# A mixture-of-experts layer on one core: the prompt's expert values by one dense pass over the whole value table instead of row gathers

## The chip, the core and the metric

The kernel runs on one core of a Trainium2 chip: TensorE (PE, with its weight loads PEld), VectorE (DVE), ScalarE (ACT), GpSimd (POOL), the DMA queues of SyncE (SP), ACT and POOL, and 16 DMA engines between HBM and the on-chip memory. TensorE's granted clock has two levels, 1.2 and 2.4 GHz, which the profile gives as 0.5 and 1.0. The metric is the device time in microseconds (us) of one execution. Everything is in 32-bit floats.

## What is computed

One step of a one-layer decoder for 256 prompt tokens and 64 sample tokens (8 sequences of 8), model width 2048. After attention and a short convolution come the parts that the change is about:

```python
def peer_ffn(n, wq, sub_keys, u_tab, v_tab):       # n: tokens x 2048
    qh = (xc @ wq).reshape(T, 8, 2, 128)           # 8 heads, 2 half queries
    s = einsum("trhk,hnk->trhn", qh, sub_keys)     # 128 half keys a side
    sv, si = top_k(s, 16)
    cand = sv[:, :, 0, :, None] + sv[:, :, 1, None, :]
    cidx = si[:, :, 0, :, None] * 128 + si[:, :, 1, None, :]
    fv, fi = top_k(cand, 16)
    eidx = take_along_axis(cidx, fi)               # 8 x 16 = 128 experts a token
    g = softmax(fv)
    act = gelu(einsum("td,trkd->trk", xc, u_tab[eidx]))
    return einsum("trk,trkd->td", g * act, v_tab[eidx])
h = h + peer_ffn(rmsnorm(h), ...)
y = h + sigmoid(rmsnorm(h) @ w_gate) * (p @ w_ple)
```

`u_tab` (keys) and `v_tab` (values) have 16384 rows of 2048 floats each, 134 MB a table. An expert's number is 128 i + j from its two half keys i and j. Each token uses 128 of the 16384 rows of each table.

## The kernel before

The program is written for each engine by hand: the order of the instructions in an engine's block is its order in time, and semaphores tie the engines together. Buffers are slices of one `arena`; PSUM is eight tensors `bank`.

From its start to about 538 us the kernel computes the input projection (the helper at L1747, 128x512 products), the compressed keys and the first half of the queries. From then on an outer loop of 80 **steps** runs through DVE, ACT, PE and POOL alike. A step `k` handles 4 picks each for 32 tokens: `i, s = divmod(k, 8)` gives the sub-block `i` of 32 tokens (8 prompt sub-blocks, then 2 of the samples) and the place in it. The 128 partitions of a gathered tile hold 32 tokens times 4 pick groups.

- POOL (L657 to L675) issues per step four indirect DMAs of key rows (`u_row[j]`, L669) and four of value rows (`v_row[j]`, L674); each brings 128 rows of 8 KB, 1 MB. Each waits until its one buffer has been used in the step before. POOL runs through them in order: 4 keys, 4 values, and so on.
- DVE (`group`, L1521) does four dot products of a gathered key tile with the replicated token rows (L1530), waits for ACT's gelu (L986), multiplies by the softmax weights (L1537) and spreads the four columns of weights to four 128x32 matrices `diag` (L1539).
- PE (`weighted_tile`, L2171 to L2183) multiplies each 128x32 `diag` by the value tile, four products of 512 columns for one gathered tile, each of which writes another 32 partitions of one PSUM bank.

```python
for q in range(4):
    ins = pe.matmul(bank[i % 2][32 * q:32 * q + 32, :], diag[:, k % 2, j, :], v_row[j][:, 512 * q:512 * q + 512],
                    start=(s == 0 and j == 0), stop=(s == SSTEP - 1 and j == 3))
```

- At a sub-block's end ACT copies the bank out (`acc_out`, L998) and DVE adds it to `h` (`add_peer`, L1554).

Steps 0 to 31 also carry other work, in program order between the steps' own: the late input projections (steps 0 to 6, `late_quarter`, L2197), attention (steps 8 to 16), the output projection (17 to 20, `project_b`, L2108 and L2112) and the second half of the queries (23 to 26, `queries_b`, L2131). Step k of sub-blocks 0 to 7 also holds a part of the choice of experts for the next sub-block (`pick`, from L1448 on). Steps 64 to 79 (the samples' own) carry the prompt's gate: `hT_out`, 32 quarters of `prompt_gate` (L2306, four 128x512 products each) in steps 67 to 79, `gate_sigmoid` (L981) and `prompt_y` (L1567). What follows step 79 is the gate of the samples (L2342).

SP loads weights in its own order. Its three-deep or four-deep rings (`fill_b`, `ple_load`, `gate_w`) refill when PE has used a slot.

## Time and profile before

| | |
|---|---|
| median of 3 runs | 2518.28 us (2516.59 to 2526.69) |
| profiled execution | span 2524.0 us; no separate time of it is listed, its span lies inside the range of the three runs |
| instructions | 21534 |
| busy share of the span | PE 67%, PEld 36%, DVE 46%, ACT 13%, POOL 36% |
| DMA | 908.75 MB, mean 360 GB/s; indirect gathers 671.13 MB |
| mean granted TensorE clock | 0.786 |

A span runs from the first instruction to the last. A wide product of 32-bit floats appears in PE's rows as two matmul records, so a count there is twice the count in the code. Busy time of PE is modelled, since matmuls are pipelined; the distance between pieces of the chain is the better measure of their pace. The chain is followed back from the last instruction to what released it.

### The profile page before, as it was taken

The page shows a single profiled execution, that of the slowest core. Times are in us where ns is not written, and L with a number is a line of the kernel's source. Part 1 is how long each engine was busy: PE and PEld are TensorE (multiplying, and loading weights), DVE is VectorE, ACT ScalarE, POOL GpSimd, SP SyncE. Part 2 cuts the span into 40 slices and gives each one's busy share as a digit, 9 for nine tenths or more (in the row PEclk, how much of TensorE's full clock was granted, in tenths as well). Part 3 has the DMA queues.
Part 4 walks back from the last instruction along what each step waited for, and adds up shares of the span by engine and source line. Part 5 has one row for each costly group of instructions (what it writes and reads, how often), then busy time and mean ns, then how long its engine had stood idle before and what let it go on. Part 6 is the DMA issues. An engine that isn't in the chain of part 4 may idle for free.

```text
span 2524.0 us, 21534 instructions
## 1 busy us (share of the span) xinstructions
PE 1685.6 (67%) x8372; PEld 917.0 (36%) x8372; DVE 1161.0 (46%) x2146; ACT 320.3 (13%) x705; POOL 913.2 (36%) x644
## 2 busy tenths in 40 slices
PE   8999989997997649688788332233333223577778
PEld 3445665696775337433376000000000000122224
DVE  2010322134455763544533666565565765644433
ACT  0000221010002322200200100101001012101002
POOL 0000000012234443422533556565666665645440
PEclk9998997998998776599699666656666665778799
DMA  9943483779999997999999999999999999999998
GB/s 358 333 164 123 125 315 107 268 254 411 366 399 375 369 379 301 391 382 373 400 411 360 418 418 422 421 421 421 422 421 421 421 421 418 402 416 416 416 415 325
DMA packets 215844, 908.75 MB, mean 360 GB/s; under 512 B 17350, under 2 KB 40879, under 8 KB 131808
## 3 DMA queue, kind: packets, MB, share of 16 engines
q0 software_dynamic: 92160, 671.13, 64.4%
q1 hardware_dynamic: 123126, 235.36, 26.3%
q8 instruction: 65, 1.06, 0.2%
q10 hardware_dynamic: 458, 0.91, 0.1%
q14 instruction: 35, 0.29, 0.0%
HBM read 895.31 MB, written 14.53 MB: 360 GB/s over the span
## 4 chain that ended last, share of the span: by engine, by line
DMA 48%; PE 40%; DVE 4%; POOL 3%; issue 3%; ACT 2%; SPq 0%; ACTq 0%; DVEq 0%; PEldq 0%; POOLq 0%
DMA arena<-in_peer_v,arena 31%; PE bank L1747 9%; PE bank L2182 5%; DMA arena<-in_w_in 5%; PE bank L2197 5%; DMA arena<-in_peer_u,arena 4%; DMA arena<-in_peer_wq 3%; DMA arena<-in_w_out 3%; PE bank L1821 3%; PE bank L1958 2%; PE bank L1934 2%; PE bank L2306 2%; PE bank L2131 2%; POOL arena L669 2%; PE bank L2108 1%
## 5 line engine op out<-in xcount | busy, mean ns | idle before, releaser
L1530 DVE CUSTOM_DVE_ANT_0 arena<-arena 128x2048 f32<-128x2048 f32 x320 | 730.7, 2292 | 581.5 <-DMA arena<-in_peer_u,arena 578.1
L2182 PE MATMUL bank<-arena 128*32 128x512 f32 x2560 | 459.9, 823 | 672.7 <-DVE arena L1539 539.1
L669 POOL DMA_INDIRECT arena<-in_peer_u,arena x320 | 561.2, 1754 | 860.6 <-DVEq L1509 566.4
L674 POOL DMA_INDIRECT arena<-in_peer_v,arena x320 | 351.7, 1099 | 689.6 <-PE bank L2182 663.2
L2182 PEld LDWEIGHTS bank<-arena 128*32 128x32 f32 x2560 | 67.1, 127 | 1003.7 <-DVE arena L1539 522.6
L1747 PE MATMUL bank<-arena 128*128 128x512 f32 (+2 forms) x544 | 216.3, 558 | 5.4 <-PE bank L1747 4.1
L2197 PE MATMUL bank<-arena 128*128 128x192 f32 x1024 | 189.9, 348 | 24.4 <-DMA arena<-in_w_in 23.2
L2197 PEld LDWEIGHTS bank<-arena 128*128 128x128 f32 x1024 | 181.5, 205 | 45.6 <-DMA arena<-in_w_in 28.5
L1747 PEld LDWEIGHTS bank<-arena 128*128 128x128 f32 (+1 forms) x544 | 101.4, 208 | 116.7 <-issue 116.4
L2306 PE MATMUL bank<-arena 128*128 128x512 f32 x256 | 125.6, 650 | 0.0
L986 ACT ACTIVATE arena<-arena 128x4 f32<-128x4 f32 x80 | 16.8, 210 | 849.6 <-DVE arena L1530 849.4
L2131 PE MATMUL bank<-arena 128*128 128x192 f32 x512 | 98.5, 356 | 14.2 <-DMA arena<-in_peer_wq 14.1
L1537 DVE TENSOR_TENSOR arena<-arena 128x4 f32<-128x4 f32 x80 | 13.1, 163 | 201.8 <-ACT arena L986 200.9
L2131 PEld LDWEIGHTS bank<-arena 128*128 128x128 f32 x512 | 93.9, 210 | 29.6 <-DMA arena<-in_peer_wq 15.0
L2306 PEld LDWEIGHTS bank<-arena 128*128 128x128 f32 x256 | 53.1, 211 | 78.7 <-issue 78.7
L2108 PE MATMUL bank<-arena 128*128 128x512 f32 x128 | 69.1, 690 | 17.0 <-DMA arena<-in_w_out 16.2
L1821 PE MATMUL bank<-arena 128*128 128x285 f32 x256 | 63.4, 410 | 1.3 <-DVE arena L1200 0.8
L1958 PE MATMUL bank<-arena 128*128 128x128 f32 x512 | 58.4, 276 | 1.8 <-PE bank L1958 0.9
L1934 PE MATMUL bank<-arena 128*128 128x512 f32 x128 | 58.9, 614 | 0.6
L1958 PEld LDWEIGHTS bank<-arena 128*128 128x128 f32 x512 | 57.5, 192 | 2.7 <-issue 1.4
L1448 DVE MAX8 arena<-arena 128x8 f32<-128x128 f32 (+1 forms) x120 | 32.5, 325 | 52.3 <-ACT arena L855 50.5
L1821 PEld LDWEIGHTS bank<-arena 128*128 128x128 f32 x256 | 49.4, 194 | 14.6 <-DVE arena L1200 0.8
(270 smaller groups left out, 1490.5 us busy)
## 6 DMA issues: line engine op xcount, KB each, us to landing
arena<-in_w_in SPq DMA_DIRECT2D x22, 2048.0 KB, 9.4
arena<-in_w_in SPq DMA_DIRECT2D x32, 1024.0 KB, 14.6
arena<-in_w_out SPq DMA_DIRECT2D x8, 2048.0 KB, 9.7
arena<-in_peer_wq SPq DMA_DIRECT2D x8, 2048.0 KB, 8.1
arena<-in_w_out SPq DMA_DIRECT2D x16, 1024.0 KB, 16.3
arena<-in_peer_wq SPq DMA_DIRECT2D x16, 1024.0 KB, 23.0
arena<-in_ple_gate SPq DMA_DIRECT2D x32, 512.0 KB, 15.4
arena<-in_ple_gate SPq DMA_DIRECT2D x6, 2048.0 KB, 13.3
```

The costliest lines, as they stand in the source:

```text
L669: pool.indirect_dma_start(u_row[j], None, I["peer_u"][0], bass.IndirectOffsetOnAxis(idx[:, i, c + j:c + j + 1], 0)).then_inc(u_in[j], 16)
L674: pool.indirect_dma_start(v_row[j], None, I["peer_v"][0], bass.IndirectOffsetOnAxis(idx[:, i, c + j:c + j + 1], 0)).then_inc(v_in[j], 16)
L1530: dve.tensor_tensor_reduce(out=u_row[j], in0=u_row[j], in1=rep_of(i), scale=1.0, scalar=0.0, op0=ALU.mult, op1=ALU.add, accum_out=a4[:, pa ...
L1747: ins = pe.matmul(bank[3 * par + t][0:ROWS[t], 0:width], xT[:, 8 * half + k, 128 * t:128 * t + ROWS[t]], ring[slot][:, k, 0:width], start= ...
L1821: ins = pe.matmul(bank[hb][:, 0:(SEQS + 1) * NWIN], w1[:, m, hb * 128:hb * 128 + 128], view, start=(m == 0), stop=(m == BLK - 1))
L1934: ins = pe.matmul(bank[4 * part + n - N_OUT][:, :], xT_a[:, 8 * (1 - part) + k, :], ring[slot][:, k, :], start=(k == 0), stop=(k == 7))
L1958: ins = pe.matmul(bank[4 * ((n + 1) % 2) + sub][:, 0:128], ring[slot][:, k, 128 * sub:128 * sub + 128], nT_a[:, 8 * half + k, :], start=(h ...
L2108: pe.matmul(bank[4 + 2 * (blk % 2)][:, :], out_T(4 * q + k, 1), ring_b[ring_of(f)][:, k, :], start=(q == 0 and k == 0), stop=(q == 3 and k ...
L2131: ins = pe.matmul(bank[4 + sub][:, 0:192], ring_b[ring_of(f)][:, k, 128 * sub:128 * sub + 128], nT_b[:, 4 * q + k, :], start=(q == 0 and k ...
L2182: ins = pe.matmul(bank[i % 2][32 * q:32 * q + 32, :], diag[:, k % 2, j, :], v_row[j][:, 512 * q:512 * q + 512], start=(s == 0 and j == 0), ...
L2197: ins = pe.matmul(bank[4 + x][:, 0:192], ring_c[f % 3][:, k, 128 * x:128 * x + 128], xn_T[:, 4 * q + k, :], start=(q == 0 and k == 0), sto ...
L2306: ins = pe.matmul(bank[4 + t][:, :], hT[:, 2 * part + k, 128 * t:128 * t + 128], gate_w[gate_slot(q)][:, k, :], start=(part == 0 and k == ...
```

## The change

For the 64 steps of the prompt (`LAST = DSUBS * SSTEP = 64`) the value rows are no longer gathered and the `diag` matrices no longer built. In their place:

1. The gelu is taken once for a sub-block (32 columns, `a32`), and DVE turns the 32x32 blocks of weights so that picks lie on partitions (`turn_weights`).
2. In **batches** of 4 tokens (64 in all, one a step from step 8 on, the last 8 together in step 64) ACT makes a one-hot matrix of each pick's half key i (`hot_rows`: four Squares of 128x128 and a Relu of 128x512), DVE one of its half key j times its weight (`hot_columns`: four 128x128 operations), and PE multiplies them (`spread_picks`: four 128x128 products), which gives each token's weights of all 16384 experts. ACT copies them out (`spread_copy`) and writes them to HBM, 2 MB for a sub-block.
3. After that comes one dense pass over the value table (`dense_group`): 32 groups of 32 products of 128x128 weights by 512 columns, placed between the value tiles of the samples' steps 65 to 74. SP loads the table's rows in 1 MB pieces into four buffers (`dense_rows`, 128 pieces), and the weights in 16 chunks of 1 MB (`dense_weights`), which ACT puts in order (`dense_turn`). DVE adds each finished bank to `h` (`dense_out`, 128 of them).
4. The prompt's gate moves behind the dense pass, into steps 75 to 79: `h_turns` and `hT_out` in step 75, eight quarters of `prompt_gate` in each of steps 75 to 78, two banks instead of one set.
5. `weighted_tile` is issued for steps 64 to 79 alone. `project_b` and `queries_b` no longer hold tiles between their quarters; the batch of the step comes behind them.

Semaphores are merged and renamed (`rb_in` to `ring4_in`, `rc_in` to `ring3_in`, `w1_in` to `half_in`).

```diff
+DSUBS = 8
-    LAST = 8 * SSTEP
+    LAST = DSUBS * SSTEP
+    DENSE0, GATE0 = 1, 11
+    def groups_at(i, j):
+        n, slots = 4 * (i - DENSE0) + j, 4 * (GATE0 - DENSE0)
+        if not 0 <= n < slots:
+            return range(0)
+        return range(n * GROUPS // slots, (n + 1) * GROUPS // slots)
+    def batches_at(k):
+        if k < SSTEP or k > LAST:
+            return range(0)
+        return range(k - SSTEP, k - SSTEP + 1) if k < LAST else range(BATCHES - 8, BATCHES)
...
SP
+        def dense_weights(c):
+            for t in range(2):
+                if c:
+                    sp.wait_ge(dense_set, 2 * c + t - 1)
+                sp.dma_start(dense_in[t].rearrange("p s j t -> p s (j t)"),
+                             w_dram.rearrange("s i n -> i s n")[:, 4 * t:4 * t + 4, 256 * c:256 * c + 256])                  .then_inc(half_in[t], 16)
+        def dense_rows(n):
+            c, half, pair = n // 8, n // 4 % 2, n % 4
+            if n >= 4:
+                sp.wait_ge(dense_used, n - 3)
+            j0 = 8 * c + 2 * pair
+            sp.dma_start(dense_v[n % 4], v_rows[:, j0:j0 + 2, 1024 * half:1024 * half + 1024]).then_inc(ring4_in[n % 4], 16)
+        sp.wait_ge(spread_out, 16 * (DSUBS - 1))
+        sp.wait_ge(spread_last, 16)
...
POOL
+            if k < LAST:
+                continue
             for j in range(4):
-                if k:
-                    pool.wait_ge(v_used, 4 * (k - 1) + j + 1)
+                if k > LAST:
+                    pool.wait_ge(v_used, 4 * (k - LAST - 1) + j + 1)
+                else:
+                    pool.wait_ge(spread_mm, BATCHES - 8)
+                    pool.wait_ge(spread_out, 16 * (DSUBS - 1))
...
ACT
+        def hot_rows(n):
...
+            for x in range(4):
+                ins = act.activation(rows[:, x, :], key_iota, ACT.Square, scale=-1.0,
+                                     bias=pick_i[:, i % 4, t0 + x:t0 + x + 1])
+            ins.then_inc(squared, 1)
+            act.wait_ge(squared, n + 1)
+            act.activation(rows, rows, ACT.Relu, scale=-1.0, bias=1.0).then_inc(hot_i_ready, 1)
...
DVE
+        def hot_columns(n):
...
+            for x in range(4):
+                ins = dve.tensor_scalar(hot_j[place][:, par, x, :], key_iota, pick_j[:, i % 4, t0 + x:t0 + x + 1],
+                                        wT[:, i % 2, t0 + x:t0 + x + 1], ALU.is_equal, ALU.mult)
+            ins.then_inc(hot_j_ready, 1)
+        def behind_dot(i, j):
+            if i == 0 and j == 0:
+                turn_weights(DSUBS - 1)
+                for n in batches_at(LAST):
+                    hot_columns(n)
+            for g in groups_at(i - 1, j):
+                dense_out(g)
...
             if between:
                 between()
-            if k >= 2:
-                dve.wait_ge(v_used, 4 * (k - 1))
-            dve.wait_ge(gelu_done, k + 1)
-            dve.tensor_tensor(w4[:, par, :], w4[:, par, :], wgt[:, i, c:c + 4], ALU.mult).then_inc(weighed, 1)
+            if k < LAST:
+                return
...
-        extra = {2: lambda: (gate_rms(), hT_out(0)), 3: lambda: hT_out(1),
-                 6: lambda: prompt_y(0), 9: lambda: prompt_y(1), 12: lambda: prompt_y(2), 15: lambda: prompt_y(3)}
+        extra = {GATE0: lambda: (hT_out(), gate_rms()), GATE0 + 1: lambda: prompt_y(0), GATE0 + 2: lambda: prompt_y(1),
+                 GATE0 + 3: lambda: prompt_y(2), GATE0 + 4: lambda: prompt_y(3)}
...
PE
+        def dense_group(g):
+            c, half = divmod(g, 2)
...
+            for pair in range(4):
+                n = 4 * g + pair
+                pe.wait_ge(ring4_in[n % 4], dense_v_count(n))
+                for x in range(4):
+                    t, q = divmod(x, 2)
+                    if pair == 0 and 4 * g + x >= 6:
+                        pe.wait_ge(dense_ev, 4 * g + x - 5)
+                    for j in range(2):
+                        ins = pe.matmul(dense_bank(g, x)[:, :], dense_w[c % 2][:, 2 * pair + j, t].rearrange("p s t -> p (s t)"),
+                                        dense_v[n % 4][:, j, 512 * q:512 * q + 512],
+                                        start=(pair == 0 and j == 0), stop=(pair == 3 and j == 1))
...
         for i in range(2 * SSTEP):
+            if i == GATE0:
+                h_turns()
...
-            weighted_rows(LAST + i)
...
+            for j in range(4):
+                for g in groups_at(i, j):
+                    dense_group(g)
+                weighted_tile(LAST + i, j)
+                if GATE0 <= i < GATE0 + 4:
+                    for q in range(2):
+                        prompt_gate(8 * (i - GATE0) + 2 * j + q)
```

How instructions move shows best at three places. GpSimd, whole program, before: keys (L669) and values (L674) take turns from step 0 on.

```order
L669 DMA arena<-in_peer_u,arena 128x2048 [waits idx_ready,mm_done]
L669 DMA arena<-in_peer_u,arena 128x2048 x3
L674 DMA arena<-in_peer_v,arena 128x2048 x4
L669 DMA arena<-in_peer_u,arena 128x2048 [waits u_used] x4
L674 DMA arena<-in_peer_v,arena 128x2048 [waits v_used] x4
L669 DMA arena<-in_peer_u,arena 128x2048 [waits u_used] x4
L674 DMA arena<-in_peer_v,arena 128x2048 [waits v_used] x4
```

The change (L752 keys, L762 values): the same stretch, and the place where step 64 begins.

```order
L752 DMA arena<-in_peer_u,arena 128x2048 [waits idx_ready,mm_done]
L752 DMA arena<-in_peer_u,arena 128x2048 x3
L752 DMA arena<-in_peer_u,arena 128x2048 [waits u_used] x28
...
L752 DMA arena<-in_peer_u,arena 128x2048 [waits u_used,idx_ready]
L752 DMA arena<-in_peer_u,arena 128x2048 [waits u_used] x3
L762 DMA arena<-in_peer_v,arena 128x2048 [waits spread_out,spread_mm] x4
L752 DMA arena<-in_peer_u,arena 128x2048 [waits u_used] x4
L762 DMA arena<-in_peer_v,arena 128x2048 [waits v_used] x4
```

The first 64 steps hold keys alone, and the first value rows wait for the spread weights (`spread_out`, `spread_mm`).

VectorE, one step between 28 and 63, before: four dots (L1530, each with the instruction that reads its sum), the weights and `diag`.

```order
L1530 ISA arena<-arena 128x2048 [waits u_in0,dve_step]
L1530 ISA arena 128x1
L1530 ISA arena<-arena 128x2048 [waits u_in1]
L1530 ISA arena 128x1
L1530 ISA arena<-arena 128x2048 [waits u_in2]
L1530 ISA arena 128x1
L1530 ISA arena<-arena 128x2048 [waits u_in3]
L1530 ISA arena 128x1
L1537 TENSOR_TENSOR arena<-arena 128x4 [waits gelu_done,v_used]
L1539 TENSOR_TENSOR arena<-arena 128x128 [waits weighed]
```

The change, such a step (L1721 dots, L1687 `hot_columns`):

```order
L1721 ISA arena<-arena 128x2048 [waits u_in0,dve_step]
L1721 ISA arena 128x1
L1721 ISA arena<-arena 128x2048 [waits u_in1]
L1721 ISA arena 128x1
L1721 ISA arena<-arena 128x2048 [waits u_in2]
L1721 ISA arena 128x1
L1721 ISA arena<-arena 128x2048 [waits u_in3]
L1721 ISA arena 128x1
L1687 TENSOR_SCALAR arena<-arena 128x128 [waits spread_mm]
L1687 TENSOR_SCALAR arena<-arena 128x128 x3
```

The wait for gelu in each step is gone; four 128x128 operations have come in behind the dots.

TensorE, steps 64 to 68, before: L2182 are the tiles of the steps (16 products of 32 weight columns a step), L2331 the turning of `h`, L2297 and L2306 the prompt's gate.

```order
L2182 MATMUL bank<-arena 32x512 x512
L2331 MATMUL bank<-arena 128x128 x16
L2182 MATMUL bank<-arena 32x512 x16
L2331 MATMUL bank<-arena 128x128 x16
L2182 MATMUL bank<-arena 32x512 x16
L2297 MATMUL bank<-arena 128x512 x4
L2306 MATMUL bank<-arena 128x512 x8
L2182 MATMUL bank<-arena 32x512 x16
L2306 MATMUL bank<-arena 128x512 x8
```

The change, from step 64 to the second dense group, and where the pass ends (L2374 the same tile, L2530 `dense_group`, L2545 `h_turns`, L2508 the gate):

```order
L2374 MATMUL bank<-arena 32x512 x20
L2530 MATMUL bank<-arena 128x512 x32
L2374 MATMUL bank<-arena 32x512 x4
L2530 MATMUL bank<-arena 128x512 x32
L2374 MATMUL bank<-arena 32x512 x4
...
L2530 MATMUL bank<-arena 128x512 x32
L2374 MATMUL bank<-arena 32x512 x4
L2545 MATMUL bank<-arena 128x128 x32
L2374 MATMUL bank<-arena 32x512 x4
L2508 MATMUL bank<-arena 128x512 x8
L2374 MATMUL bank<-arena 32x512 x4
```

One tile of the samples is now followed by a group of 32 products with 128 weight columns; in the whole program there are 1024 of them, and 1024 of the narrow ones are gone.

## Rows read from the trace of the kernel before

**Rows 1.** Page: TensorE busy share, granted clock and DMA share in 40 slices of the span.

```profile
PE   8999989997997649688788332233333223577778
PEclk9998997998998776599699666656666665778799
DMA  9943483779999997999999999999999999999998
```

**Rows 2.** Page: the chain that ended last, shares by line.

```profile
DMA arena<-in_peer_v,arena 31%; PE bank L1747 9%; PE bank L2182 5%; DMA arena<-in_w_in 5%; PE bank L2197 5%; DMA arena<-in_peer_u,arena 4%; DMA arena<-in_peer_wq 3%; DMA arena<-in_w_out 3%; PE bank L1821 3%; PE bank L1958 2%; PE bank L1934 2%; PE bank L2306 2%; PE bank L2131 2%; POOL arena L669 2%; PE bank L2108 1%
```

**Rows 3.** Windows by stage: busy us (instructions) of PE, PEld, DVE, ACT, POOL; clock, DMA, GB/s.

```profile
538.00:799.00 261.00, 228.53 (x1320) 195.02 (x1324) 120.80 (x262) 22.68 (x92) 72.48 (x64) 0.93 0.95 372
799.00:1034.00 235.00, 155.66 (x977) 108.89 (x981) 147.51 (x365) 74.05 (x182) 108.45 (x75) 0.71 0.92 359
1034.00:1252.00 218.00, 173.85 (x763) 78.31 (x767) 106.53 (x190) 21.58 (x52) 75.88 (x57) 0.79 0.98 383
1252.00:1375.00 123.00, 108.76 (x660) 90.65 (x664) 43.24 (x43) 10.16 (x27) 33.83 (x29) 0.91 0.98 390
1375.00:2102.00 727.00, 229.97 (x1310) 31.96 (x1306) 448.05 (x762) 71.79 (x95) 436.02 (x292) 0.63 1.01 420
2102.00:2477.00 375.00, 252.27 (x852) 79.74 (x848) 182.17 (x207) 40.67 (x59) 186.30 (x125) 0.77 1.01 414
2477.00:2524.00 47.00, 36.48 (x304) 22.85 (x296) 12.95 (x24) 10.12 (x19) 0.00 (x0) 0.92 0.81 292
```

**Rows 4.** The same windows, line L1539 alone: its count is the steps in the stretch.

```profile
538.00:799.00 261.00, 2.33 (x8) 0.93 0.95 372
...
1375.00:2102.00 727.00, 10.49 (x36) 0.63 1.01 420
2102.00:2477.00 375.00, 4.66 (x16) 0.77 1.01 414
```

**Rows 5.** Chain in order of time: start us, us, what; a steady step, a warm tile.

```profile
1103.04 1.00 PE bank L2182 x8
...
1548.81 17.96 DMA arena<-in_peer_v,arena
```

**Rows 6.** VectorE groups by form: xcount | busy us, mean ns | idle before, releasers.

```profile
L1530 DVE CUSTOM_DVE_ANT_0 arena<-arena 128x2048 f32<-128x2048 f32 x320 | 730.7, 2292 | 581.5 <-DMA arena<-in_peer_u,arena 578.1 <-DVE arena L1280 0.4 <-DVE arena L1632 0.3
...
L1554 DVE TENSOR_TENSOR arena<-arena 32x2048 f32<-32x2048 f32 x9 | 20.5, 2280 | 0.2
...
L1567 DVE TENSOR_TENSOR arena<-arena,bank 128x512 f32<-128x512 f32 x8 | 5.1, 682 | 20.2 <-ACT arena L981 20.2
...
L1280 DVE TENSOR_SCALAR arena<-arena 128x128 f32<-128x128 f32 x16 | 3.8, 279 | 0.0
```

**Rows 7.** Timeline near 1555 us: GpSimd issues one key gather.

```profile
1555.29 2.18 POOL L669 DMA_INDIRECT arena<-in_peer_u,arena  x1 [0.30 <-issue]
```

**Rows 8.** Chain in order of time, before the front end and in it.

```profile
906.79 36.51 DMA arena<-in_state_win
...
1068.93 19.65 DMA arena<-in_w_out
...
1226.03 22.64 DMA arena<-in_peer_u,arena
```

**Rows 9.** TensorE groups by form: the prompt gate.

```profile
L2306 PE MATMUL bank<-arena 128*128 128x512 f32 x256 | 125.6, 650 | 0.0
```

**Rows 10.** Chain in order of time: 16 full-width products at a time.

```profile
86.71 14.01 PE bank L1747 x32
...
2388.82 14.76 PE bank L2306 x32
```

**Rows 11.** ScalarE groups by form.

```profile
L866 ACT ACTIVATE arena<-bank 128x512 f32<-128x512 f32 x16 | 9.4, 598 | 24.5 <-PE bank L2022 24.5
...
L1053 ACT ACTIVATE arena<-arena 128x128 f32<-128x128 f32 x8 | 2.4, 294 | 8.0 <-DVEq L1634 8.0
```

**Rows 12.** Line L669 (key gathers), DMA to landing.

```profile
DMA to landing us min/median/max: 6.1/16.5/23.1
```

More of the change, by code:

```diff
@@ L330, in ring_of, with dense_v_count, gate_count, dense_w_count @@
         return f % 3 if f < 16 else f % 4
+    def dense_v_count(n):
+        return 16 * (sum(ring_of(f) == n % 4 for f in range(32)) + n // 4 + 1)
+    def gate_count(q):
+        if q >= 29:
+            return 16 * 3
+        return 16 * ((11, 11, 10, 0, 0)[q % GW] + q // GW + 1)
+    def dense_w_count(c):
+        return 16 * (2 + c + 1)
     def ring_count(f):
@@ new lines, in spread_copy @@
+        def spread_copy(n):
+            i, t0 = n // 8, 4 * (n % 8)
+            act.wait_ge(spread_mm, n + 1)
+            if n % 8 == 0 and 0 < i < DSUBS - 1:
+                act.wait_ge(spread_out, 16 * i)
+            act.activation(spread[batch_place(n)[0]][:, :, t0:t0 + 4],
+                           batch_bank(n)[:, :].rearrange("p (t j) -> p j t", t=4), ACT.Copy).then_inc(spread_ev, 1)
+            if n % 8 == 7:
+                act.wait_ge(spread_ev, n + 1)
+                act.dma_start(w_dram[i], spread[batch_place(n)[0]].rearrange("p j t -> p (j t)"))                   .then_inc(spread_out if i < DSUBS - 1 else spread_last, 16)
@@ new lines, in step_batches, with dense_turn @@
+        def step_batches(k):
+            for n in batches_at(k):
+                hot_rows(n)
+                if n:
+                    spread_copy(n - 1)
+            if k == LAST:
+                spread_copy(BATCHES - 1)
+        def dense_turn(c):
+            if c >= 2:
+                act.wait_ge(dense_used, 8 * (c - 1))
+            for t in range(2):
+                act.wait_ge(half_in[t], dense_w_count(c))
+                act.activation(dense_w[c % 2][:, :, t], dense_in[t].rearrange("p s j t -> p j s t"), ACT.Copy).then_inc(dense_set, 1)
@@ L2176, in weighted_tile @@
             if j == 0:
[L2177 to L2180 removed]
+                pe.wait_ge(diag_ready, k - LAST + 1)
+            pe.wait_ge(v_in[j], 16 * (k - LAST + 1))
             for q in range(4):
@@ L2242, in _, with spread_picks @@
             late_quarter(0, q)
+        def spread_picks(n):
+            place, par = batch_place(n)
+            pe.wait_ge(hot_i_ready, n + 1)
+            pe.wait_ge(hot_j_ready, n + 1)
+            if n >= 2:
+                pe.wait_ge(spread_ev, n - 1)
+            for x in range(4):
+                ins = pe.matmul(batch_bank(n)[:, NKEY * x:NKEY * x + NKEY], hot_i[place][:, par, x, :], hot_j[place][:, par, x, :],
+                                start=True, stop=True)
+            ins.then_inc(spread_mm, 1)
         for k in range(EARLY):
@@ L2288, in prompt_gate @@
             blk, part = divmod(q, 8)
-            if part == 0:
-                if blk == 0:
-                    pe.wait_ge(hT_ev, 4)
-                else:
+            if blk == 0:
+                pe.wait_ge(hT_ev[part % 2], part // 2 + 1)
+            elif part == 0 and blk >= 2:
+                pe.wait_ge(y_ready, blk - 1)
+            if part == 7:
+                if blk:
                     pe.wait_ge(y_ready, blk)
```

303 lines of the change are left out of this document (187 added, 116 removed).

## The prediction

> **What bounds the kernel now.** I read the slices first. TensorE is busy to 80 or 90% in the first half and to 30% in slices 22 to 34, where the DMA engines stand at 90% or more and the clock falls to 0.6 [rows 1]. The chain names the owner: 31% of the span is value rows in flight [rows 2]. Cut at the borders of the work, it reads so [rows 3]: a stretch of late projections (538 to 799), two of attention and output projection (to 1252), one of queries (to 1375), then 36 steps with nothing else (1375 to 2102), the samples' 16 steps with the prompt's gate (to 2477) and 47 us of the samples' gate. In the 36 steps [rows 4] the DMA share is 1.01 at 420 GB/s, and a step takes 727 / 36 = 20.2 us, eight gathers of 1.05 MB at that rate. DVE is busy for 448 of those 727 us, PE for 230. A link of the chain there is one flight of value rows, 18 us [rows 5]. So the long stretch is bound by bytes, and the change takes half of a step's bytes away there. What it puts behind is bound by something else.
>
> **Steps 0 to 7 (261 us before).** PE carries the stretch: 228.5 us of products, 28 tiles of about 1.0 us among them [rows 3, 5]. Without the tiles it has 200 us, plus some waits for projection weights, which share the DMA with half the gathers. I take 228. Ends: 205 and 250.
>
> **Steps 8 to 27 (235 + 218 + 123 = 576 us).** 80 tiles leave PE's order: -80 at 1.0 us each, more where the clock was low. Waits for loads shrink, because they queued behind eight gathers: half of the 36.5 us for the samples' window, half of the 22.6 us for keys, and some 25 of the four waits like the 19.7 us one for output weights [rows 8], -55 in all. Added: in each step PE stands until ACT and DVE have made the batch's matrices behind the step's own work, and then runs four small products. ACT needs 4 x 0.294 + 0.598 us [rows 11], DVE 4 x 0.279 us [rows 6]; part of it is hidden, 1.2 us a step stays, +24. That gives 465. The floor is PE's own work, 438 - 80 = 358 us, plus 24; the ceiling, if only the tiles go, 520. So step 27 ends at 538 + 228 + 465 = 1231 instead of 1375.
>
> **Steps 28 to 63 (727 us).** Bytes: four gathers at 420 GB/s are 10 us a step, and 0.6 us for the spread weights. GpSimd issues a key gather in 2.18 + 0.30 us [rows 7], 9.9 us a step. DVE has the most: 448 us, less 10.5 for the diagonals [rows 4], less five additions of 2.28, plus 36 x 4 x 0.279 = 40 for the one-hot columns [rows 6], = 466. With 0.5 us a step for waits between engines I get 484, 13.4 us a step, and DVE becomes the bound. ACT (2.4 us a batch with the 0.598 us copy) and PE hide under it; if that cover went, they would still fit in 10 us. Ends: 440 (waits vanish and choices overlap) and 560 (four buffers do not hide a flight; below). Step 63 ends at 1231 + 484 = 1715 instead of 2102: 387 us gained, of which the next part spends more than all.
>
> **From step 63 to the first dense group: 60 us.** The last eight batches wait for step 63's gelu. ACT makes and copies them in 8 x 2.4 = 19 us, then 2 MB go to HBM, 1 MB comes back and is put in order, about 45 to 50 us after step 63. Meanwhile value gathers of step 64 stand on GpSimd until sub-block 6 is written, and the keys of step 65 stand behind them on that queue; DVE does eight batches of columns (9 us) between its first and second dot of step 64. Step 65's first tile stands ahead of the first dense group on PE, and its diagonal comes two rounds of flight and four dots later, at about 60 us. Ends: 45 and 90.
>
> **The dense pass.** 1024 products of 128x128 by 512. The input projection shows this shape with new weights for each: 32 records, which are 16 products, in 14.0 us [rows 10]; that it is two records a product shows at the gate, 128 products in the code and 256 records [rows 9]. So 0.876 us each, 897 us. They replace 1024 narrow products that came four abreast at 1.0 us a tile, 256 us, and lay under DMA. With 40 tiles of the samples (40 us) and 15 us of waits at the two places in which a tile has no group ahead of it and behind ACT's copy of a sub-block: 952 us. Evictions (128 x 0.68 us on DVE [rows 6]) and ACT's ordering hide beneath. Bytes hide too: 134 + 17 MB and ten steps of 8.4 MB are 235 MB, 560 us at 420 GB/s. The clock should stay at the upper of its two levels, as wherever PE shows a 9 in the first slices [rows 1]. Ends: 925 and 1010.
>
> **The gate and the end.** Turning `h`, its roots and the diagonal of step 75: 17 us. Then 128 gate products and 20 of the embedding at 0.876 are 130 us, no longer beneath gathers; 16 tiles 16 us; and before each of steps 76 to 78 PE stands while ACT does two sigmoids and DVE four operations of 0.68 us [rows 6], about 8.5 us each with a colder clock behind it, 25. Together 188. The before trace has 14.8 us for 16 gate products in the open [rows 10]. The samples' gate stays: 47 us from the last diagonal [rows 3], 50 with the last sigmoid. Ends for both: 215 and 280.
>
> **Sum.** 1715 + 60 + 952 + 188 + 50 = 2965 for a span that is 2524.0 now, 5.7 us above the median of the runs; so +441 us on 2518, **about 2959 us**. The gathers saved 387 us of cover, and the tail costs 1250 us where it cost 422.
>
> **A rule against the rows.** The 14.0 us above is 0.44 us a record. The Trainium skill, page "TensorE: Matmul & The Clock Gate", section "Back-to-back issue gap", gives a stream of weight loads and products about 131 ns for 512 columns; at two records a product the pass would by that estimate take 268 us and the kernel 2330. The row decides.
>
> **Rivals.**
> 1. *The dense pass starves* (0.09). Four buffers, each used for 8 x 0.876 = 7.0 us, so a piece must land within some 21 us. Gathers with eight in flight landed in 6.1 to 23.1 us, median 16.5 [rows 12]. Always 23.1 us would be (23.1 + 7.0) / 4 = 7.5 us a piece, +66: 3025; twice that gap, 3090. Against it: half the load of before. The table's rows are read at a pitch of 1 MiB a partition, which no row here shows. The Trainium skill, page "DMA: Bandwidth & Descriptors", section "Latency and other measured facts", has copies slow at large powers of two, 207 of 214 GB/s at 512 KiB and 164 at 2 MiB; by that estimate a quarter at most is lost, which would still hide.
> 2. *Key steps are bound by flight* (0.09). If a flight stays at 16.5 us [rows 12], a step takes 16.5 + 2.3 = 18.8 us, 677 us for the 36: +193, 3150; half way, 3055. Against it: the flight was long because eight shared the engines.
> 3. *The front end gains more* (0.09): near the floor of 382 us for steps 8 to 27, 2876.
> 4. *The clock falls inside the pass* (0.03): a tenth of it at half pace costs 90 us, 3050.
> 5. *Faster than before* (0.03): wide products cost no more than narrow ones. If the array took four wide products in the 1.0 us in which it takes four narrow ones, the pass would be 256 us and the kernel 2318. Its place is `dense_group` and it decides below (2959 - 2518) / 1024 = 0.43 less than 0.876, at 0.45 us a product. The measured 0.876 and the gate's 14.8 us for 16 speak against it; only that no row shows 900 us of such products in one piece speaks for it. No change at all (0.01) would need a value close to that 0.45. That the gathers are not gone is ruled out by GpSimd's order.
>
> **How the numbers follow.** The forecast has 0.66, its own range 2855 to 3085: the ends of the front end (-86, +60), key steps (-44, +76), start (-15, +30), pass (-27, +58) and gate and end (-23, +42) do not fall together; as the root of the sum of squares they make -103 and +124. The range 2820 to 3110 takes in rivals 3 and 4 and most of 1 and 2. A measurement of this kernel tells a change from none at about 0.5%, 13 us. Faster has rival 5's 0.03, no change 0.01, slower the rest, 0.96.
>
> **What would show it.** Right: about 13 to 14 us between groups of four dots in steps 28 to 63, DVE near 95% and DMA under 90% there; step 63 near 1715; 1024 wide products at 0.87 to 0.89 us in one stretch of 950 us with the clock at 1.0, DMA at about half, DVE waiting for PE; a chain whose largest share is the dense product. Wrong: pieces of the table ahead of TensorE's waits in the pass; step spacing of 16 us or more with DVE waiting for keys; wide products well under 0.8 us.

## The result, and the profile after

The kernel before took 2519.61 us (median of 4 runs, 2516.59 to 2526.69) and the changed kernel 2995.67 us (4 runs, 2992.07 to 3000.04): 1.189 times as long, 95% interval 1.186 to 1.192. The forecast was 2959 us, slower. The profiled execution of the changed kernel has a span of 2998.2 us.

Its page shows TensorE's busy share, the granted clock and the DMA share in 40 slices (compare [rows 1]):

```profile
PE   8999899898677788721111135999999999999888
...
PEclk9999979999656797855555557999999999999999
...
DMA  9843647888365989768988887766776657674896
```

The long stretch at 9 for the DMA engines is gone. In its place stand five slices in which TensorE is nearly idle (19 to 23) and then twelve, 26 to 37, in which it is at 9 with its clock at the upper level. Cut at the same borders of the work as [rows 3] (steps 0 to 7, 8 to 27, 28 to 63, start of the pass, the pass, the gate, the samples' gate), with the same columns, busy us of PE, PEld, DVE, ACT, POOL, then clock, DMA share, GB/s:

```profile
538.00:764.00 226.00, 194.13 (x1120) 188.98 (x1109) 121.24 (x271) 19.60 (x84) 60.41 (x36) 0.93 0.80 305
764.00:1237.00 473.00, 358.67 (x1684) 272.71 (x1685) 297.20 (x627) 115.00 (x308) 138.89 (x80) 0.71 0.75 282
1237.00:1754.00 517.00, 109.75 (x656) 98.36 (x654) 454.39 (x846) 148.47 (x283) 269.92 (x143) 0.54 0.82 310
1754.00:1833.00 79.00, 24.32 (x112) 16.52 (x112) 35.48 (x70) 38.39 (x70) 25.23 (x18) 0.54 0.96 381
1833.00:2766.00 933.00, 925.46 (x2356) 395.15 (x2352) 181.26 (x226) 31.93 (x41) 112.56 (x75) 1.00 0.66 241
2766.00:2951.00 185.00, 161.42 (x468) 63.47 (x468) 56.09 (x73) 22.09 (x31) 39.29 (x33) 0.94 0.82 297
2951.00:2998.00 47.00, 37.06 (x310) 22.69 (x308) 14.89 (x29) 10.50 (x21) 0.00 (x0) 0.98 0.82 297
```

Against the terms of the prediction: 226 us (228 forecast), 473 (465), 517 (484), 79 (60), 933 (952), 185 (188), 47 (50). Step 63 ends at 1754 where it ended at 2102, 348 us earlier; from there to the end it takes 1244 us where it took 422.

The page's groups show the products, the rows' landing time and what the other engines wait for:

```profile
L2530 PE MATMUL bank<-arena 128*128 128x512 f32 x2048 | 890.3, 596 | 7.4 <-ACT arena L1125 4.4
...
L1700 DVE TENSOR_TENSOR arena<-bank,arena 128x512 f32<-128x512 f32 x128 | 88.5, 692 | 655.3 <-PE bank L2530 655.3
...
arena<-in_peer_v SPq DMA_DIRECT2D x128, 1024.0 KB, 5.6
```

1024 products are 2048 records; TensorE is idle before them for 7.4 us in all, while DVE waits 655 us for them. A piece of 1 MB lands in 5.6 us. The chain that ended last has the product as its largest share:

```profile
PE bank L2530 29%; DVE arena L1721 8%; PE bank L1947 6%; PE bank L2389 4%; PE bank L2508 4%; DMA arena<-in_peer_u,arena 3%; DMA arena<-in_w_in 3%; PE bank L2326 2%; PE bank L2021 2%; PE bank L2374 2%; PE bank L2134 2%; PE bank L2158 2%; PE bank L2306 2%; POOL arena L752 2%; DMA arena<-in_peer_wq 1%
```

Two other places left the forecast. VectorE's waits in steps 28 to 63 (engine line waited for: us, times, longest us):

```profile
DVE arena L1687 <- PE bank L2443: 43.5, 2, 26.9
DVE arena L1721 <- DMA arena<-in_peer_u,arena: 26.9, 22, 6.8
```

The first is VectorE at the one-hot columns of steps 27 and 28: it waits until TensorE has run the small products two batches back. The longer of the two waits stands in the timeline as

```profile
1245.17 1.11 DVE L1687 TENSOR_SCALAR arena<-arena 128x128 f32<-128x128 f32 x4 [26.95 <-PE bank L2443]
```

so it began at 1218, and 19 of its 27 us lie ahead of the border at 1237; 25 of the 43.5 us lie in the stretch. The small products stand in TensorE's order behind 128 records of query weights at a time, which themselves waited (chain, in order of time: start, us, what):

```profile
1186.05 36.49 DMA arena<-in_peer_wq
...
1222.59 18.50 PE bank L2326 x96
...
1245.13 22.50 PE bank L2326 x128
```

And the start of the pass, in the same view:

```profile
1787.87 1.91 ACT arena L1055
...
1794.18 25.08 DMA arena<-expert_weights
1819.29 1.06 ACT arena L1125
1820.37 9.40 DMA arena<-expert_weights
1829.79 1.06 ACT arena L1125
1830.85 0.10 ACT arena L1078
...
1831.51 1.94 PE bank L2374 x8
1833.45 28.71 PE bank L2530 x64
```

L1125 puts a coordinate pair's weights in order (`dense_turn`), L1078 is the gelu of step 65, L2374 that step's tile. ScalarE stands at the weights of the first two pairs before it gets to the gelu, and the tile is ahead of the first product. VectorE's waits from 1764 to 1833 show the other end of it:

```profile
DVE arena L1732 <- ACT arena L1078: 30.1, 2, 29.9
```

L1732 scales step 65's weights for its diagonal. L1055, ahead of the first load of weights, is ScalarE copying the tokens of the next sub-block to all partition groups; SyncE's first load waits for it too.

### The profile page after: what moved, and what is told of

Read it like the earlier page. It is cut to its first block, busy times and chain, and to the rows that moved or that the text cites. A ratio compares the mean times of both kernels' runs of the same rounds, so it can differ in the third digit from the quotient of the medians.

```text
span 2998.2 us, 23064 instructions
## 1 busy us (share of the span) xinstructions
PE 2310.3 (77%) x8884; PEld 1367.1 (46%) x8884; DVE 1259.2 (42%) x2426; ACT 454.1 (15%) x1017; POOL 646.5 (22%) x388
## 4 chain that ended last, share of the span: by engine, by line
PE 66%; DVE 15%; DMA 10%; ACT 4%; issue 2%; POOL 2%; SPq 1%; DVEq 0%; PEldq 0%; ACTq 0%
PE bank L2530 29%; DVE arena L1721 8%; PE bank L1947 6%; PE bank L2389 4%; PE bank L2508 4%; DMA arena<-in_peer_u,arena 3%; DMA arena<-in_w_in 3%; PE bank L2326 2%; PE bank L2021 2%; PE bank L2374 2%; PE bank L2134 2%; PE bank L2158 2%; PE bank L2306 2%; POOL arena L752 2%; DMA arena<-in_peer_wq 1%
## 5 line engine op out<-in xcount | busy, mean ns | idle before, releaser
L2530 PE MATMUL bank<-arena 128*128 128x512 f32 x2048 | 890.3, 596 | 7.4 <-ACT arena L1125 4.4
L752 POOL DMA_INDIRECT arena<-in_peer_u,arena x320 | 538.4, 1683 | 1308.6 <-DVE arena L1721 665.6
L1721 DVE CUSTOM_DVE_ANT_0 arena<-arena 128x2048 f32<-128x2048 f32 x320 | 720.5, 2289 | 187.0 <-DMA arena<-in_peer_u,arena 172.4
L2530 PEld LDWEIGHTS bank<-arena 128*128 128x128 f32 x2048 | 388.5, 191 | 510.4 <-issue 497.9
L2443 PE MATMUL bank<-arena 128*128 128x128 f32 x512 | 121.7, 414 | 462.0 <-issue 340.1
L1700 DVE TENSOR_TENSOR arena<-bank,arena 128x512 f32<-128x512 f32 x128 | 88.5, 692 | 655.3 <-PE bank L2530 655.3
L2443 PEld LDWEIGHTS bank<-arena 128*128 128x128 f32 x512 | 105.0, 305 | 478.4 <-issue 348.2
L762 POOL DMA_INDIRECT arena<-in_peer_v,arena x64 | 107.9, 1685 | 980.0 <-PE bank L2374 962.4
L2389 PEld LDWEIGHTS bank<-arena 128*128 128x128 f32 x1024 | 178.8, 202 | 27.2 <-DMA arena<-in_w_in 14.4
L2374 PE MATMUL bank<-arena 128*32 128x512 f32 x512 | 72.3, 657 | 65.3 <-DVE arena L1733 61.4
L2508 PE MATMUL bank<-arena 128*128 128x512 f32 x256 | 120.1, 622 | 0.0
L1125 ACT ACTIVATE arena<-arena 128x1024 f32<-128x1024 f32 x32 | 32.3, 1049 | 527.9 <-PE bank L2530 480.1
L2326 PEld LDWEIGHTS bank<-arena 128*128 128x128 f32 x512 | 93.5, 210 | 13.0 <-DMA arena<-in_peer_wq 11.3
L1687 DVE TENSOR_SCALAR arena<-arena 128x128 f32<-128x128 f32 x256 | 72.1, 362 | 55.0 <-PE bank L2443 54.5
L2508 PEld LDWEIGHTS bank<-arena 128*128 128x128 f32 x256 | 49.6, 199 | 73.5 <-issue 73.5
L1092 ACT ACTIVATE arena<-arena 128x128 f32<-128x128 f32 x256 | 81.4, 391 | 2.0 <-ACT arena L1104 1.6
L2306 PE MATMUL bank<-arena 128*128 128x512 f32 x128 | 65.7, 661 | 5.6 <-DMA arena<-in_w_out 5.6
```

The source lines that it names most:

```text
L752: pool.indirect_dma_start(u_row[j], None, I["peer_u"][0], bass.IndirectOffsetOnAxis(idx[:, i, c + j:c + j + 1], 0)).then_inc(u_in[j], 16)
L762: pool.indirect_dma_start(v_row[j], None, I["peer_v"][0], bass.IndirectOffsetOnAxis(idx[:, i, c + j:c + j + 1], 0)).then_inc(v_in[j], 16)
L1721: dve.tensor_tensor_reduce(out=u_row[j], in0=u_row[j], in1=rep_of(i), scale=1.0, scalar=0.0, op0=ALU.mult, op1=ALU.add, accum_out=a).then_ ...
L2306: pe.matmul(bank[4 + 2 * (blk % 2)][:, :], out_T(4 * q + k, 1), ring_b[ring_of(f)][:, k, :], start=(q == 0 and k == 0), stop=(q == 3 and k ...
L2326: ins = pe.matmul(bank[4 + sub][:, 0:192], ring_b[ring_of(f)][:, k, 128 * sub:128 * sub + 128], nT_b[:, 4 * q + k, :], start=(q == 0 and k ...
L2389: ins = pe.matmul(bank[4 + x][:, 0:192], ring_c[f % 3][:, k, 128 * x:128 * x + 128], xn_T[:, 4 * q + k, :], start=(q == 0 and k == 0), sto ...
```

## Experiments

All are edits of the changed kernel. Each is timed beside the kernel before, which had a median of 2521 us beside the four runs on the pass, 2524 beside the one-hot columns and the three single seams, and 2516 beside the fifth buffer, both together and all four mends. Gains are counted from the changed kernel's median of 2995.7, whose own four executions lie within 8 us. A gain of less than 10 us is therefore small against what runs and sessions differ by. Windows come from one execution each; the changed kernel's is the slowest of its four.

### What surrounds the pass, and what the pass costs

**No pass.** `GROUPS` is 0, and nothing of the pass is loaded or computed:

```
-    GROUPS = 32
+    GROUPS = 0
...
-                dense_turn(0)
-                dense_turn(1)
```

> Leaves out the whole dense pass (no table rows, no weights fetched back, no products, no additions to h), so the prompt's expert values are missing from the output; all else is as in the changed kernel, the one-hot stages of steps 0 to 63 included. It asks what everything around the pass costs. In the changed kernel the pass and the eleven value-and-key steps in it last 933 us; without it steps 64 to 74 go at the pace of such steps in the kernel before (727 us for 36, 20.2 us each, [rows 3]), 222 us for eleven. My theory: 2998 - 933 + 222 - 20 (no turning of weights before the first product) = about 2270, range 2220 to 2310. The pass then adds some 730 us, and the changed kernel would need it for at most 250 us more than those steps to equal the kernel before. Rival (the added one-hot stages are what costs the time, not the pass): 2450 or more.

Measured: 2235 us (2234.7 to 2235.3, 2 runs), 0.886 of before and inside the range of 2220 to 2310. So the new way without the pass saves 2521 - 2235 = 286 us, one-hot stages included, and the pass adds 2996 - 2235 = 761. The second number is what makes the change a loss. The rival, that the one-hot stages cost the time, falls. The pass would have to add less than 286 us to break even.

**Half of the products.**

```
-                    for j in range(2):
+                    for j in range(1):
...
```

> Leaves out every second product of the dense pass (512 of 1024), so the prompt's expert values are half of what they should be; loads, waits, additions and the order of the rest are unchanged. The changed kernel's pass is 933 us with TensorE busy 925. My theory: TensorE alone sets the pass down to the floor that its transfers set. They are 241 GB/s for 933 us, some 225 MB, and the most that a stage of this kernel moved is about 320 to 350 GB/s, so the floor is 640 to 700 us; TensorE would need 933 - 512 x 0.864 = 491. So the pass falls by 230 to 290 and the kernel to 2710 to 2770. Rival 1 of the prediction (the pass starves on its rows): less than 60 us gained, 2940 or more. Rival 5's reckoning (products are the only price, break-even at 0.45 us each): 442 gained, 2556.

**Ten of 32 products.** The same, and `if pair in (1, 2) and x < 3: continue`, which leaves 320 of 1024 products.

> Leaves out 22 of every 32 products of the dense pass, so TensorE is left with 10 per group (320 in all, about 280 us) and the 44 narrow tiles of steps 64 to 74; every load stays. It measures the floor of the pass that is not TensorE's products. My theory: the floor is the transfers', 640 to 700 us, so this run gains less than 60 us over the run with half the products: 2690 to 2750. If products alone counted: 933 - 704 x 0.864 = 325 for the pass, 2390. If the fetch depth of four tiles of 1 MB set the pace, each landing 5.6 us after its issue, the rows need no more than 128 x 5.6 / 4 = 180 us and would not show. In every case it says what the change could have been worth with TensorE products at a third of their price.

Measured: 2656.6 us with half of the products (2655.6 to 2657.6, 2 runs; ratio 1.053, 1.050 to 1.057) and 2648.2 with ten of 32 (2647.3 to 2649.0, 2 runs; 1.050, 1.046 to 1.054). Their windows of the pass, half first, in the columns above:

```profile
1832.00:2426.00 594.00, 514.97 (x1332) 205.71 (x1331) 176.66 (x223) 32.66 (x41) 99.36 (x75) 0.94 0.98 377
```

```profile
1832.00:2414.00 582.00, 386.33 (x933) 140.00 (x931) 177.25 (x222) 33.12 (x41) 105.13 (x74) 0.81 0.99 384
```

TensorE's time falls by 411 us in the first, but the pass only by 339, since the DMA engines are then busy to 98% of it. Leaving out 192 more products gives 12 us in the window and 8 in the whole. So the pass has a floor of about 582 us that its bytes set, at 384 GB/s and not at the 320 to 350 that I expected; that was the miss of these two expectations, whose runs ended 53 and 42 us below their ranges. The 381 GB/s of the stretch from 1754 to 1833 and the 420 of [rows 3] had already stood against the expected rate. The ten-of-32 run has the groups

```profile
L2532 PE MATMUL bank<-arena 128*128 128x512 f32 x640 | 357.2, 709 | 195.5 <-DMA arena<-in_peer_v 173.9 <-issue 16.1 <-ACT arena L1125 4.4
```

TensorE now waits 174 us for the rows of the table, where the changed kernel waits 3.0. With under a third of the products the kernel is still 5% slower than before. A cheaper product alone does not make this pass pay: its bytes would have to go, too.

**No table rows.** `dense_rows(n)` and TensorE's wait for it only for n < 4.

> The rows of the value table are fetched for the first four pieces alone, and all products read these (so the prompt's expert values are wrong); 124 of 128 transfers of 1 MB go, and TensorE's waits for them. All products stay. My theory: the fetches are hidden behind TensorE (its waits for the rows are 3.0 us in the pass), so 0 to 5 us are gained: 2990 to 2998. Rival 1 of the prediction, that the pass starves on rows or that the stream of rows slows the gathers around it: 60 us gained or more, 2935 or less.

Measured: 2996.7 us (2986.2 to 3009.6, 4 runs), no difference from 2995.7 that this spread would show. Its window of the pass:

```profile
1823.00:2753.00 930.00, 925.41 (x2356) 394.27 (x2352) 180.84 (x226) 31.93 (x41) 112.67 (x75) 1.00 0.27 102
```

130 MB fewer, and the pass takes 930 us instead of 933. At its real number of products the pass is TensorE's alone; starving on rows is ruled out.

### Which resource binds steps 28 to 63

**One-hot columns for four batches only.**

```
+            if n not in (0, 1, 56, 57):
+                dve.tensor_scalar(hot_j[place][:, par, 0, 0:1], key_iota[:, 0:1], ...).then_inc(hot_j_ready, 1)
+                return
```

> VectorE computes the weighted one-hot columns of four batches alone (the first two of each buffer) and for the other 60 one column in place of four blocks of 128, so the weights of the pass are wrong; signals, waits and the work of every other engine stay. It takes some 60 x 4 x 279 ns = 67 us from VectorE, of which 41 lie in steps 28 to 63, 23 before and 8 in step 64. My theory: steps 28 to 63 are bound by VectorE (busy 453 us of 492, keys late by 27 in all), so most of the 41 is gained there, with 5 of it spent as more waiting for keys, and of the 31 outside perhaps 8: 40 to 50 gained, 2945 to 2955. Rival 2 of the prediction (the flight of the keys sets the pace of these steps): under 10 gained there, under 15 in all, 2980 or more.

**A fifth buffer for keys.**

```
+    key_row = u_row + v_row[3:]
+    def key_place(n): return n % 5 if n < 4 * LAST else n % 4
-                    pool.wait_ge(u_used, 4 * (k - 1) + j + 1)
+                    pool.wait_ge(u_used, key_before(n))
```

> A fifth buffer for the keys of steps 0 to 63 (the place of one value buffer, which the changed kernel leaves empty until step 64): gather n goes to buffer n mod 5 and waits for dot n - 5, not n - 4. Nothing is left out. The run without VectorE's one-hot columns gained 17 us where VectorE's work fell by 67 (31 of it in steps 28 to 63, where the time fell by 14), so VectorE is not alone in setting the pace of these steps. My theory now: a buffer's round (dot 2.3 us, release and issue 2.5, flight 8.5) is 13.3 us and VectorE's work per step 13.0, so both bind together; with the fifth buffer the waits for keys (26.9 us in steps 28 to 63, 24.3 in 8 to 27) go for the most part: 20 to 35 gained, 2960 to 2976. Rival (VectorE alone sets the pace, the prediction's reason): under 8 gained.

**Both.**

> Both edits together: the fifth key buffer, and VectorE's one-hot columns computed for four batches alone (the weights of the pass are wrong). If round of the buffers and VectorE bind together, the two gains together are more than their sum: the columns alone gave 17, and now most of the 41 us in steps 28 to 63 and some of the 23 before come on top of the fifth buffer's gain: 55 to 80 gained, 2915 to 2940. If only one of the two bound, the sum of the single gains is the most (17 plus what the fifth buffer alone gives). If the transfers' rate binds next (86 per cent of the DMA engines' time in steps 28 to 63 already): 35 to 50 gained, 2945 to 2960.

Measured: 2978.5 us (2971.5 to 2982.8), 2984.9 (2983.2 to 2988.1) and 2959.8 (2955.8 to 2964.0), 4 runs each: 17, 11 and 36 us gained. Windows of steps 28 to 63, with the border 9 us ahead of step 28's first dot as in the changed kernel, where they are 517 us (the expectations cut later and have 492 us for it); columns alone, fifth buffer alone, both:

```profile
1230.00:1735.00 505.00, 111.17 (x656) 99.79 (x654) 425.14 (x736) 148.34 (x282) 275.30 (x143) 0.54 0.83 317
```

```profile
1227.00:1730.00 503.00, 109.44 (x656) 97.66 (x654) 451.88 (x844) 148.34 (x282) 260.81 (x139) 0.54 0.81 318
```

```profile
1224.00:1706.00 482.00, 111.42 (x660) 99.99 (x659) 423.29 (x739) 148.73 (x284) 255.40 (x139) 0.54 0.85 333
```

VectorE's work falls by 29 us with the first edit, but the stretch by 12; its waits for keys rise from 26.9 to 38.0 us, and so take back 11 of the 29. The fifth buffer gives 14 with VectorE's work nearly unchanged (452 for 454), and its waits for keys fall to 15.7. So both VectorE's work and the arrival of keys count in these steps. The first edit gained far less than the 40 to 50 expected, and a little more than rival 2 allowed (12 against 10 there, 17 against 15 in all). The fifth buffer's 11 us in the medians is by itself not clear of noise (ratios to the kernel before of 1.185 and 1.189, with intervals that overlap); the shorter waits for keys are what speaks for it. Together the edits give 35 in the stretch where the single ones sum to 26, and 36 us in the medians where they sum to 28. That the two help each other more than their sum is not shown: the surplus of 8 or 9 us is no more than executions of one kernel differ by. The way of a late key stands in the changed kernel's chain:

```profile
1621.02 2.31 DVE arena L1721 x2
1623.33 0.26 issue
1623.59 2.74 POOL arena L752
1626.34 0.30 issue
1626.64 1.91 POOL arena L752
1628.55 0.30 issue
1628.85 1.91 POOL arena L752
1630.76 0.99 issue
1631.76 8.48 DMA arena<-in_peer_u,arena
```

From the first dot of a step to the landing of the next step's last key this is 19.2 us: a dot of 2.3, three issues of 1.9 to 2.7 that stand on GpSimd ahead of the key that was late, and a flight of 8.5. The flight is counted from the start of the key's own issue, so the expectation's 13.3 us, which adds an issue to it, has that issue twice. All key gathers of the stretch:

```profile
DMA to landing us min/median/max: 5.5/7.9/16.0
```

With the median, a buffer's round without a queue is 2.3 + 0.3 + 7.9 = 10.5 us (an estimate), under VectorE's 454 / 36 = 12.6 a step. It is the issues queued on GpSimd and the longer flights that make single keys late; which of the two does more, no run separates.

All three expectations were too high; the sizes of the last two rested on all key waits going, and 15.7 us of 26.9 stayed with the fifth buffer. A part was also given back: in the profiled execution with the fifth buffer step 63 ended 24 us earlier, but the first product of the pass came only 17 earlier, and the end too. There the stretch from step 63 to the first product takes 86 us and not 79.

### The seams

**Start of the pass.**

```
-                dense_turn(0)
-                dense_turn(1)
+                dense_turn(0)
...
+            if k == LAST + 1:
+                dense_turn(1)
```

and group 0 one slot earlier, ahead of the first tile of step 65.

> Two shifts at the start of the pass, nothing left out: ScalarE turns the second coordinate pair's weights after the GELU of step 65 and not before it, and the first dense group stands ahead of the first weighted tile of step 65. In the changed kernel the first product came 69 us after step 63 (1764 to 1833), while ScalarE waited 25.1 us for the weights it had sent out and 9.4 for the next pair before it got to the GELU on which the tile waits. My theory (this order of ScalarE holds the first product, not the keys of step 65 as the prediction had it): the first product starts when the first pair is turned, 10 to 13 us earlier: 2980 to 2988. Rival (the keys of step 65, or the second pair's weights, hold the pass anyway): under 4 gained, 2990 or more.

Measured: 2989.1 us (2986.4 to 2991.2, 4 runs), 6.6 gained where 8 to 16 were expected; by the ratios to the kernel before (1.185 and 1.189, with intervals that overlap) this gain is not clear of noise. What came next on the chain was the table's own first rows:

```profile
1791.49 29.60 DMA arena<-in_peer_v
```

The first product starts at 1821.2 and not at 1833.4, 12 us earlier as forecast, though a few of these came from steps ahead of the edit. The DMA share of the start was 0.96 in the changed kernel already. So ScalarE's order was the nearest cause, and right behind it lies the landing of the first weights and rows together. (The expectation counts its 69 us from 1764, 10 us behind the border that this text uses for step 63.)

**Gate first.** In `for j in range(4)`, for i over `GATE0`, the two `prompt_gate` calls ahead of `weighted_tile`.

> In steps 76 to 78 TensorE issues the two quarters of the gate ahead of each weighted tile and not behind it; nothing is left out. In the changed kernel TensorE stands idle 4.7 to 5 us at the start of each of these steps, since the tile's diagonal is behind the sigmoid and the new y of the block before, and the first tile after it is slow (1.94 us against 1.00). My theory: the next block's first quarters cover this, 5 us plus up to 1 in each of three steps: 12 to 18 gained, 2978 to 2984. Rival (the samples' gathers or the gate's own weights set the end): under 5 gained.

Measured: 2979.2 us (2977.0 to 2988.4, 4 runs), 16.5 gained. TensorE's wait at the tiles of the gate stage, after the change and then in this run:

```profile
PE bank L2374 <- DVE arena L1733: 22.1, 4, 7.7
```

```profile
PE bank L2374 <- DVE arena L1733: 7.7, 1, 7.7
```

Three of the four waits are gone, 14.4 us. The other 2 us would fit the tile that no longer comes first after a pause, but are too few to be told from noise.

**One-hot rows first.** `step_batches(k)` at the top of ScalarE's step for k of 17 to 27.

> In steps 17 to 27 ScalarE computes its one-hot rows and empties the last batch's bank at the top of a step, ahead of the square roots and copies of the query chain, and not behind them; nothing is left out. In the changed kernel TensorE waited 43.3 us in 15 times for these rows in steps 8 to 27, which is one part of what the prediction priced at 1.2 us a step. My theory: some 20 to 30 us of it are given back, less what the queries' own copies come late: 10 to 25 gained, 2970 to 2985. Rival (TensorE's waits there are slack, since the query weights, 36.5 us in one landing, set the end of the stage): under 5 gained, or a loss, 2990 or more.

Measured: 2974.0 us (2966.3 to 2984.0, 4 runs), 22 gained. TensorE's wait for these rows in steps 8 to 27, cut at 1237 (the expectation's 43.3 us reach to 1272), fell from the first of these lines to the second:

```profile
PE bank L2443 <- ACT arena L1096: 37.5, 13, 7.8
```

```profile
PE bank L2445 <- ACT arena L1096: 22.3, 7, 7.8
```

That is 15 us; where the other 7 come from, the lines do not say.

**All four mends**, with nothing left out.

> The changed kernel with all that was found around the pass mended and nothing left out: one-hot rows first in steps 17 to 27 (21.7 us gained alone), the shifts at the pass's start (6.6), the gate's quarters first in steps 76 to 78 (16.5), and the fifth key buffer (20 to 35 expected). The places are apart in time, so the gains should add: 65 to 80, 2916 to 2931. The theory that TensorE's products set the rest says that this is still 400 us more than the kernel before (2521), since the pass itself stays at 925 to 935 us.

Measured: 2947.2 us (2942.9 to 2948.2, 4 runs), 1.169 times the kernel before (1.165 to 1.173). 48.5 gained where the single gains sum to 56 and 65 to 80 were expected. Counted with the 11 us that the fifth buffer brought alone and not with 20 to 35, the miss is the 7 us between 48.5 and 56, which is within noise. At the start the pass waits for its first rows (29.2 us in TensorE's waits). The pass itself:

```profile
1797.00:2733.00 936.00, 927.79 (x2360) 394.60 (x2359) 180.58 (x224) 34.03 (x43) 112.98 (x75) 0.99 0.68 246
```

Everything around the pass mended is worth a tenth of the 476 us lost. No complete version beats the kernel before.

## Why the prediction was right, and where it was off

**Sign and cause: right, and shown.** The forecast put 387 us of saved cover against a tail that grows from 422 to 1250 us, of which 952 are the dense pass. Measured were 348 and 1244, with the pass at 933. The product took 890.3 / 1024 = 0.869 us against the 0.876 of [rows 10]; the waits in the pass were 7.4 us against 15. Halving the products alone gave 339 us, and taking the rows away gave nothing, so at its full number of products the pass is set by them and not by their operands' transfer. The row decided rightly: a record here takes 0.43 us, at a granted clock of 1.00. The trace does not agree with the 131 ns for 512 columns of the Trainium skill, page "TensorE: Matmul & The Clock Gate", section "Back-to-back issue gap", by which the pass would have taken an estimated 268 us.

**Steps 0 to 27: right in sum.** 699 us against 693. That the added wait would be 1.2 us a step was too little: TensorE waited 37.5 us for ScalarE's rows in 13 times, against 24 in the sum. The rows-first run, which took 15 us of that wait away, was 22 us faster, so the wait lay on the path. That loads and tiles gave more than forecast is what is left over by difference; no run took them alone.

**Steps 28 to 63: the largest error, +33 us.** The step that failed is "DVE becomes the bound", at 466 us of work plus 0.5 us a step for waits. VectorE's work was 454. But 63 us of the stretch were not work, and not 18. Two things make up most of them: 25 us, the part behind 1237 of the two waits at the border, behind the query weights on TensorE, which I had priced nowhere (a batch's products stand in TensorE's order behind whole columns of the second half of the queries), and 26.9 for keys. Another 4 us are waits for ScalarE and 7 are gaps too short to be listed. And VectorE is not alone: with 29 us of its work gone the stretch fell by 12, and with a fifth key buffer and all its work by 14. So a part of rival 2's mechanism was there, at a median flight of 7.9 us and not 16.5; I had weighed it as one or the other. Of the signs named, a step took 517 / 36 = 14.4 us and not 13 to 14, VectorE was busy 88% and not 95, and the DMA share was 0.82, under 0.90 as forecast.

**The start of the pass: size 79 against 60, reason wrong.** I named two rounds of flight ahead of step 65's diagonal. In the trace step 65's dots are done and VectorE waits 29.9 us for the gelu behind `dense_turn(1)`. The step that failed is the one that lists what stands ahead of what: on ScalarE, two loads of weights stood ahead of the gelu on which TensorE's order depended. That order is worth some 11 us, from the first pair's weights in order (1820.4) to the tile (1831.5). The larger part is another term: the first pair was to be in order 45 to 50 us after step 63, and it was 66 us after, since the load began at 1794 behind ScalarE's copies and took 25.1 us with the DMA engines 96% busy.

**The gate and the end: 185 and 47 against 188 and 50.** By the gate-first run the waits between blocks, priced at 25 us, were worth 16.5, three times 5.5 and not 8.5.

**Rivals.** 1 and 4 did not come: rows were hidden, and the clock was 1.00 through the pass. (The reading behind it was loose: [rows 1] has one slice in which PE shows a 9 and the clock a 7.) 2 came in part, as said. 3 did not: steps 8 to 27 took 473 us, not 382. Of rival 5 the price was wrong as well, and the break-even of 0.45 us a product with it. It took the pass as free down to 256 us, though the forecast's own line on bytes put 560 us beneath it. The run with half of the products is a pass at 0.43 us a product, and it stands at 2657 us, 136 above before; with ten of 32, at 2648. A break-even reckoned from one resource holds only until the next one binds, and here that is before the break-even is reached. My 0.03 for a faster kernel should have been smaller still.

## What to carry to other kernels

When a gather is replaced by a dense pass over the whole table, price the pass on both of its resources before anything else: here leaving the gathers out freed 286 us, and even with under a third of its products the pass added 2648 - 2235 = 413, most of it by its bytes. When transfers that hid an engine's work go, do not name that engine as the one new bound: look also at the issues, queues and flights that feed it. Here 29 us less work for VectorE gave 12, and 11 came back as waiting for keys. And for each new wait, read what stands ahead of the awaited instruction in its engine's order, at the borders of stages above all.

## What the runs showed of the hardware that was not expected

With ten of 32 products the transfers of the pass, a mix of table rows and gathers, ran at 384 GB/s with the DMA engines 99% busy; the gathers-only steps before the change had 420 GB/s [rows 3]. A piece of the table of 1 MB, read at a pitch of 1 MiB from partition to partition, landed in 5.6 us with 66% of the DMA time taken, while in the same pass a value gather of the same size took 7.2 us and a key gather 12.9 (medians). With the DMA engines 99% busy a piece took 12.7 us. Whether the pitch of 1 MiB has a part in the 384 against 420 stays open: no run reads the table at another pitch.
